# Unfolding the sub-keys from the query weights: queries and sub-key products for every tile

## The edit

The fold goes, with its units on TensorE and ScalarE, the store of its last eighth and GpSimd's wait for its end. Every tile now takes its queries (`queries`), copies them to SBUF on ScalarE and multiplies them with the sub-keys (`sub_scores`). The sub-keys are stored to DRAM once, and from tile 2 on 1024 KB of them are loaded for each tile, beside the last eighth of the query weights, which is now read from the input. The eight late projection units move to slots 1, 3, ... 15. VectorE clears `Zb`, which lies over the sub-keys, when tile 1's scores are taken. The tables are fitted to a ninth routing piece.

```diff
@@ tables
-TENSOR_AT[35], TENSOR_AT[48], TENSOR_AT[49], SCALAR_AT[39] = 70, 88, 89, 76
+TENSOR_AT[31], TENSOR_AT[35], TENSOR_AT[48], TENSOR_AT[49], SCALAR_AT[39] = 59, 70, 88, 89, 76
...
-    return {f"n{23 + i}": first + i // per_half for i in range(8)}
+    return {f"n{23 + i}": first + i // per_half for i in range(9)}
...
-             53, 55, 57, 59, 61, 63])
+             55, 57, 59, 60, 62, 63])
...
-FOLD_SLOT, FOLDS = 1, 2
...
-LATE_SLOTS = range(17, 25)
+LATE_SLOTS = range(1, 17, 2)
@@ views
-        qT = view(1024, 2 * PH, P)
         w_part = view(1024, 2 * PH * P)
+        qT_of = [view(1024, 2 * PH, P), view(4608, 2 * PH, P)]
+        keys_part = [view(6656, 12, NK), view(3072, 4, NK)]
...
+        def keys_for(t, hp):
+
+            if not streamed(t):
+                return turned_keys[:, hp, :]
+            return keys_part[0][:, hp, :] if hp < 12 else keys_part[1][:, hp - 12, :]
@@ SyncE
+                wq_last = w_query[0].rearrange("(k p) e -> k p e", p=P)[KD - 1]
+                sp.dma_start(keys_dram[:, :], ZH[:, 0:2 * PH * NK]).then_inc(k_stored, 16)
...
-                            sp.wait_ge(w_stored, 16)
                             sp.wait_ge(w_free, 1)
                             sp.sem_inc(w_free, -1)
-                            sp.dma_start(w_part, w_dram[:, :]).then_inc(w_in, 16)
+                            sp.dma_start(w_part, wq_last).then_inc(w_in, 16)
...
+                    if streamed(t):
+                        sp.wait_ge(k_stored, 16)
+                        sp.dma_start(keys_part[0].rearrange("p a n -> p (a n)"), keys_dram[:, 0:12 * NK]).then_inc(k_in, 16)
+                        sp.dma_start(keys_part[1].rearrange("p a n -> p (a n)"), keys_dram[:, 12 * NK:16 * NK]).then_inc(k_in, 16)
@@ GpSimd
-                pool.wait_ge(s_folded, 1)
-                pool.sem_inc(s_folded, -1)
-                nc.gpsimd.memset(Zb, 0.0).then_inc(g_zero, 1)
@@ TensorE
-                def queries(q):
+                def queries(q, t):
+
+                    if streamed(t) and q == 0:
+                        pe.wait_ge(w_in, 16)
+                        pe.sem_inc(w_in, -16)
                     for i in range(2 * q, 2 * q + 2):
                         o = banks[1 + i // 8][:, (i % 8) * P:(i % 8 + 1) * P]
                         for k in range(KD):
-                            last = nc.tensor.matmul(o, wq[:, k, i * P:(i + 1) * P], h1T[:, k, :], start=k == 0, stop=k == KD - 1)
+                            w = w_part if streamed(t) and k == KD - 1 else wq[:, k, :]
+                            last = nc.tensor.matmul(o, w[:, i * P:(i + 1) * P], h1T[:, k, :], start=k == 0, stop=k == KD - 1)
...
-                def sub_scores(half, s_ready):
+                def sub_scores(half, t):
+
+                    qT = qT_of[1 if streamed(t) else 0]
+                    pe.wait_ge(b_qT, 1)
+                    pe.sem_inc(b_qT, -1)
+                    if streamed(t) and half == 0:
+                        pe.wait_ge(k_in, 32)
+                        pe.sem_inc(k_in, -32)
                     for hp in range(8 * half, 8 * half + 8):
                         last = nc.tensor.matmul(banks[1 + half][:, (hp % 8) * P:(hp % 8 + 1) * P], qT[:, hp, :],
-                                                turned_keys[:, hp, :], start=True, stop=True)
-                    last.then_inc(s_ready, 1)
-
-                def route(i, from_dram):
-
-                    half, group = i % 2, i // 2
-                    o = banks[1 + group // 2][:, 512 * (group % 2):512 * (group % 2) + 512]
...
+                                                keys_for(t, hp), start=True, stop=True)
+                    last.then_inc(b_scores, 1)
...
-                        if folded:
-                            route(n - 23, streamed(t))
...
+                        queries(n - 23, t)
+                        if n == 28:
+                            sub_scores(0, t)
+                    elif n == 31:
+                        sub_scores(1, t)
...
-                turn_query(0)
                 for s in range(USEG):
                     at(TENSOR_AT, 2 * s, 1)
                     at(TENSOR_AT, 2 * s + 1, 1)
-                    if FOLD_SLOT <= s < FOLD_SLOT + 4 * PH // FOLDS:
-                        for u in range(FOLDS * (s - FOLD_SLOT), FOLDS * (s - FOLD_SLOT) + FOLDS):
-                            fold(u)
...
@@ ScalarE: pieces 26 and 30, for every tile
-                    elif n == 26 and not folded:
+                    elif n == 26:
                         act.wait_ge(b_q_ps, 1)
                         act.sem_inc(b_q_ps, -1)
                         nc.scalar.copy(flat(qT[:, 0:8, :]), banks[1][:, :]).then_inc(b_qT, 1)
...
@@ VectorE, after tile 0's dots
+                dve.wait_ge(b_scores, 2)
+                dve.sem_inc(b_scores, -2)
+                dve.wait_ge(k_stored, 16)
+                nc.vector.memset(Zb, 0.0).then_inc(g_zero, 1)
                 scale_gates()
```

More of the change, by code:

```diff
@@ L85 @@
 LATE_MIX = phase(list(range(7, 23)) + list(range(31, 37)),
-                 [1, 2, 4, 5, 7, 8, 10, 11, 12, 13, 15, 15, 16, 17, 18, 20, 25, 26, 27, 28, 29, 30])
-LATE_MIX_PE = tensor_phase(LATE_MIX, **route_phase(21, 2), n35=31)
+                 [1, 2, 4, 5, 7, 8, 10, 11, 12, 13, 15, 15, 16, 17, 18, 20, 26, 27, 28, 29, 30, 31])
+LATE_MIX_PE = tensor_phase(LATE_MIX, **route_phase(21, 2), n35=32)
 NEXT_MIX = phase(list(range(23)) + list(range(31, 37)),
                  [31, 33, 34, 35, 36, 37, 38, 39, 40, 41, 43, 44, 45, 46, 47, 48, 49, 51, 51, 53, 55, 56, 57,
-                  61, 61, 63, 63, 63, 63])
+                  62, 62, 63, 63, 63, 63])
 NEXT_MIX_PE = tensor_phase(NEXT_MIX, **route_phase(59, 2))
@@ L223, in build @@
         gates = sb("gates", [P, 2, T, BH])
-        w_dram = nc.dram_tensor("w_dram", (P, 2 * PH * P), fp32).ap()
+        keys_dram = nc.dram_tensor("keys_dram", (P, 2 * PH * NK), fp32).ap()
         wq = sb("wq", [P, KD, 2 * PH * P])
@@ L789, in build @@
         v_rows = [V[:, 0:4, :], V[:, 4:8, :], view(0, 4, D), view(4 * D, 4, D)]
-        turned_query = V[:, :, 512:640].rearrange("p (b k) n -> p b k n", b=2)
         norm_w = dots[:, 1, 0:1]
@@ L876, in build @@
         b_projected = sem("b_projected")
-        s_folded = sem("s_folded")
+        k_stored = sem("k_stored")
+        k_in = sem("k_in")
         b_q_ps = sem("b_q_ps")
         b_qT = sem("b_qT")
[L880 to L883, removed]
         g_u = [sem(f"g_u{k}") for k in range(NU)]
@@ L887, in build @@
         g_vfree = [sem(f"g_vfree{k}") for k in range(NRING)]
-        w_stored = sem("w_stored")
         w_free = sem("w_free")
@@ L1191, in queries, with piece @@
                         for k in range(KD):
-                            last = nc.tensor.matmul(o, wq[:, k, i * P:(i + 1) * P], h1T[:, k, :], start=k == 0, stop=k == KD - 1)
+                            w = w_part if streamed(t) and k == KD - 1 else wq[:, k, :]
+                            last = nc.tensor.matmul(o, w[:, i * P:(i + 1) * P], h1T[:, k, :], start=k == 0, stop=k == KD - 1)
                     if q % 4 == 3:
                         last.then_inc(b_q_ps, 1)
-                def sub_scores(half, s_ready):
+                def sub_scores(half, t):
[5 more added lines that the diff above has]
+                        pe.sem_inc(k_in, -32)
                     for hp in range(8 * half, 8 * half + 8):
                         last = nc.tensor.matmul(banks[1 + half][:, (hp % 8) * P:(hp % 8 + 1) * P], qT[:, hp, :],
-                                                turned_keys[:, hp, :], start=True, stop=True)
-                    last.then_inc(s_ready, 1)
-                def route(i, from_dram):
-                    half, group = i % 2, i // 2
-                    o = banks[1 + group // 2][:, 512 * (group % 2):512 * (group % 2) + 512]
[L1207 to L1216, removed]
+                                                keys_for(t, hp), start=True, stop=True)
+                    last.then_inc(b_scores, 1)
+                def piece(n, t):
                     if n == 0:
@@ L1357, in piece @@
                         pe.sem_inc(b_fexT_read, -1)
[L1359 to L1377, removed]
                 def turn_gates():
@@ L1458, in _ @@
                 for n in range(NPIECE):
-                    piece(n, 0, False)
+                    piece(n, 0)
                     for v in units_beside(n):
@@ L1464, in _ @@
                         pe.sem_inc(s_wq, -64)
-                pe.wait_ge(p_psfree[0], 1)
-                pe.wait_ge(p_psfree[1], 1)
-                turn_query(0)
                 for s in range(USEG):
@@ L1533, in level, with piece @@
                     nc.scalar.copy(flat(Pm), g[0]).then_inc(b_lvPs, 1)
-                def piece(n, t, folded=True):
+                def piece(n, t):
+                    qT = qT_of[1 if streamed(t) else 0]
                     if n == 0:
@@ L1602, in piece @@
```

(9 more changed lines are left out.)

## The computation

```python
def peer_sublayer(h, w_query, sub_keys, expert_u, expert_v):
    B, S, D = h.shape
    K = PEER_TOPK
    q = jnp.einsum('bsd,de->bse', h, w_query).reshape(B, S, PEER_HEADS, 2, PEER_QUERY_DIM // 2)
    scores = jnp.einsum('bshpd,hpnd->bshpn', q, sub_keys).astype(jnp.float32)
    s_top, i_top = lax.top_k(scores, K)
    ...
    def block(args):
        xt, et, gt = args
        u = jnp.take(expert_u, et, axis=0)
        act = jax.nn.gelu(jnp.einsum('tkd,td->tk', u, xt), approximate=False) * gt
        return jnp.einsum('tk,tkd->td', act, jnp.take(expert_v, et, axis=0))
    return lax.map(block, (xb, eb, gb)).reshape(B, S, D)
```

## Where the time went without the edit

| what | before |
|---|---|
| median of 3 runs | 3770.28 us (3745.96 to 3771.09) |
| profiled execution: own time, span | 3772.23 us, 3770.4 us |
| PE busy, DVE busy, ACT busy, POOL busy | 2217.8, 2158.2, 384.3, 2090.7 us |
| DMA, mean over the span | 1195.91 MB at 317 GB/s |
| first U gather, first V gather of tile 0 | 456.39 us, 726.93 us |
| fold on PE: turning the weights (L1363), products (L1375) | 22.6 us, 39.8 us |
| late projection units on PE (L402) | 49.2 us, between 624.66 and 697.21 us |
| folded products of tile 1 (L1212), start and length | 699.52 us, 27.71 us |
| load of the last eighth of the folded weights | 6 times 1024 KB |

### Profiler output for the unedited kernel

One profiled execution on the slowest core, in us unless ns is written; L12 is line 12 of the kernel. 1 busy time (PEld: TensorE's weight loads), 2 busy tenths in 40 slices (PEclk: granted clock), 3 DMA queues, 4 the chain that ended last, 5 costly groups with the idle time before them and its releaser, 6 DMA issues. The chain is left out here.

```text
span 3770.4 us, 34521 instructions
## 1 busy us (share of the span) xinstructions
PE 2217.8 (59%) x9905; PEld 1115.4 (30%) x9905; DVE 2158.2 (57%) x6670; ACT 384.3 (10%) x701; POOL 2090.7 (55%) x2079
## 2 busy tenths in 40 slices
PE   6899868757656655635664465555653334443455
PEld 4666555324233232213321242123211000100111
DVE  4333676565667776568755775677666554444300
ACT  3322132111010010001000100010000000000000
POOL 0000155545635566756666667656666676667664
PEclk9999988867767767766767776767775556566677
DMA  8423378977959899989998999989999999999997
GB/s 286 134 72 97 110 264 316 317 259 289 347 185 330 294 347 368 403 328 349 372 402 331 366 341 398 372 325 341 408 361 347 373 375 357 386 353 385 360 338 300
DMA packets 412548, 1195.91 MB, mean 317 GB/s; under 512 B 58993, under 2 KB 135106, under 8 KB 410434
## 3 DMA queue, kind: packets, MB, share of 16 engines
q0 software_dynamic: 294912, 1073.87, 75.4%
q1 hardware_dynamic: 39970, 75.66, 5.5%
q10 hardware_dynamic: 77472, 44.08, 4.0%
HBM read 1172.46 MB, written 21.00 MB: 317 GB/s over the span
## 5 line engine op out<-in xcount | busy, mean ns | idle before, releaser
L1019 POOL DMA_INDIRECT U<-in_expert_u,eidx x1024 | 1053.1, 1028 | 608.2 <-POOLq L1018 309.1
L2195 DVE CUSTOM_DVE_ANT_0 U<-U,h1c 128x512 f32<-128x512 f32 x1368 | 873.5, 690 | 465.1 <-DMA U<-in_expert_u,eidx 267.0
L1409 PE MATMUL bank<-V,ZH 128*32 128x512 f32 x3200 | 615.8, 853 | 660.0 <-DMA V<-in_expert_v,eidxT 485.2
L1028 POOL DMA_INDIRECT V<-in_expert_v,eidxT x704 | 711.1, 1010 | 408.6 <-POOLq L1026 204.8
L1409 PEld LDWEIGHTS bank<-V,ZH 128*32 128x32 f32 x3200 | 122.8, 138 | 1059.3 <-issue 1057.1
L2184 DVE CUSTOM_DVE_ANT_0 U<-U,h1c 128x1024 f32<-128x1024 f32 x256 | 303.2, 1224 | 61.7 <-DMA U<-in_expert_u,eidx 43.4
L320 PE MATMUL bank<-V,U 128*128 128x387 f32 (+2 forms) x928 | 272.0, 451 | 10.4 <-PEq L318 10.3
L1409 PE MATMUL bank<-arena,ZH 128*32 128x512 f32 x512 | 134.4, 1013 | 199.3 <-DMA arena<-in_expert_v,eidxT 119.9
L1050 POOL COPY eidx<-eidx_n 128x128 uint32<-128x128 uint32 x8 | 3.6, 453 | 405.3 <-POOLq L1049 405.3
L1212 PE MATMUL bank<-wq,arena 128*128 128x512 f32 x400 | 194.7, 635 | 30.0 <-issue 26.0
L320 PEld LDWEIGHTS bank<-V,U 128*128 128x128 f32 x928 | 175.4, 192 | 97.0 <-issue 17.0
(11 more groups left out here) (311 smaller groups left out, 3046.2 us busy)
## 6 DMA issues: line engine op xcount, KB each, us to landing
arena<-in_w_out SPq DMA_DIRECT2D x56, 512.0 KB
U<-in_w_in ACTq DMA_DIRECT2D x36, 512.0 KB, 3.6
U<-in_expert_u,eidx POOLq DMA_INDIRECT x1024
V<-in_expert_v,eidxT POOLq DMA_INDIRECT x800
raw<-proj_dram SPq DMA_DIRECT2D x8, 1344.0 KB
wq<-in_w_query SPq DMA_DIRECT2D x4, 2048.0 KB, 15.2
proj_dram<-U ACTq DMA_DIRECT2D x35, 192.0 KB
arena<-w_dram SPq DMA_DIRECT2D x6, 1024.0 KB
```

What stands on the lines that cost most here:

```text
L1019: pool.indirect_dma_start(U[:, c % NU, :], None, expert_u[0], rows(ap=eidx[:, e, c:c + 1], axis=0)).then_inc(g_u[c % NU], 16)
L1028: pool.indirect_dma_start(v_rows[r][:, c % 4, :], None, expert_v[0], rows(ap=eidxT[:, e, token:token + 1], axis=0)).then_inc(g_v[2 * r + c ...
L1409: last = nc.tensor.matmul(acc_ps[NSTEP * j:NSTEP * j + NSTEP, 512 * n:512 * n + 512], Zb[:, at - i:at - i + NSTEP], buf[j][:, 512 * n:512 ...
L2195: ins = nc.vector.tensor_tensor_reduce(out=U[:, c % NU, lo:lo + D // 2], in0=U[:, c % NU, lo:lo + D // 2], in1=rows[:, lo:lo + D // 2], sc ...
```

## Timing with the edit

Change in run time: +0.43%.

The changed kernel took 3790.3 us as the median of 33 runs (3761.94 to 3829.6), the kernel before 3773.0 us as the median of as many (3739.9 to 3796.39). The ratio is 1.0043, with a 95% interval of 1.0024 to 1.0062.

What follows compares the result with a forecast made beforehand. The prediction took the steady stage as bound by DMA (share 0.95), but in tile 0's U stage neither DMA nor an engine as full. It summed 30 us less and 20 more to 10 to 15 us faster, 3757 us, range 3712 to 3802.

Steps and rivals of the forecast that it cites:

- TensorE's work hardly changes: Every later tile: tile 0's queries 28.9 us and sub-key products 4.0 us, against about 30 us a tile for the folded product.
- some 10 us a tile more for small products: Every later tile, on TensorE: an estimate of what the small products may add at the granted clock of 0.71.
- most of this is hidden: Later tiles: the 10 us a tile would mostly not show, since TensorE was busy 219 of 400 us.
- The 17 us for bytes: Steady stage: 1 MB of sub-keys for each of six tiles, 6.3 MB at 360 GB/s, 17 us nearly all on the path.
- The gain: Tile 0's U stage, 624 to 697 us: most of GpSimd's three row-buffer waits taken back, about 30 us.
- The opposite way that was named: Later tiles: longer chain holds up weighted sums in the V ring, 5 to 10 us of each tile's gathers lost; about 3800 us.
- The store of the sub-keys: Ahead of tile 0's loads: storing the sub-keys to DRAM may cost 3 us.

## Looking back

### Why the prediction was wrong

The prediction was 3757 us, 10 to 15 us faster: 30 us gained in tile 0's U stage, 17 us lost to 6.3 MB more of DMA, 3 us lost to a store. (The terms add up to 10 us, 3760 us.) The kernel became 0.43% slower (3790.3 against 3773.0 us, interval 0.24 to 0.62%). The time lies inside the stated range, 3712 to 3802 us, and within the 1% that was given a chance of 0.56; the direction was wrong. The "four segments" below are the 1580.7 us of the kernel before from tile 2's to tile 6's first gathers, in which tiles 4 to 7 are mixed and routed.

- **The main cause of the loss is TensorE's routing as many small products.** The change takes 256 matrix instructions a tile of 128 columns, and 32 more for the sub-keys, where 64 of 512 columns had been. In the kernel before, with nothing altered but that the folded product is taken 128 columns at a time, the time rose by 1.03% (0.68 to 1.38%), and the four segments took 1621.3 us, of which some 11 us may be the slower chip of that run; the change has 1618.3 us there. The step of the prediction that failed is "TensorE's work hardly changes", with some 10 us a tile more for small products, and "most of this is hidden". The 10 us were about right: TensorE's busy time in the four segments rose from 892 to 931 us, 9.7 us a tile. That they are hidden was wrong. The prediction set the columns of queries and folded product against each other, and the columns are indeed the same. But it spread TensorE's time over a whole segment (219 of 400 us busy). The routing lies in one stretch of 46 us in which TensorE was busy for 40 us already, with a V sum in every slot.
- **How it reaches the end.** The stretch grew from 45 to 49 us to 57 to 70 us. TensorE idles between small products, and V sums behind a bunch of them are spread out (16 products over 5.9 us instead of 1.92 us). V buffers, of which there are two groups, come free later, GpSimd's waits for them in one stretch rise from 7.3 us (of 46) to 16.4 us (of 68), and DMA slows from 382 to 350 GB/s there; behind the longest row of gaps its share fell to 0.23 for 6 us. So a segment that is bound by DMA on average was bound by TensorE in this part. Compared at the same gather, 23 of the 37.6 us that the four segments lost arose from this stretch on. The other 14 us are not accounted for; 12.7 us, in part regained, were lost at the start of the first segment, while VectorE stood 19.59 us for tile 3's scores.
- **The 17 us for bytes were wrong too.** The same load and store added to the kernel before gave a ratio of 0.9979 (0.9948 to 1.0011), and the change without the load, which chooses other experts for tiles 2 to 7, was no faster (1.0067 to the kernel before). A DMA share of 0.95 over a segment still had room for 1 MB a tile.
- **The gain was sized rightly.** The U stage became 34.5 us shorter in the trace, and 21.7 to 34.5 us in four kernels with the same early slots. With the late units put back in slots 17 to 24 it was 14.9 us shorter; what their place adds lies between 6.8 us, against a run on the same chip, and 19.6 us. Nor is all of the gain kept up to tile 2's first gathers: the trace shown is 35.9 us ahead there, but tile 1's segment, which took 392.1 us before and 386.2 us here, took 396.0 to 413.3 us in the other three kernels with these early slots. What is left is spent again within the four segments (37.6 us more in the trace shown).
- **The opposite way that was named was near in time, by another path.** The prediction said that a longer chain of query, copy and sub-key product could hold up the V sums in the two-deep ring and cost 5 to 10 us of each tile, 3800 us. The V sums were held up, and the segments lost 15.2, 5.2, 16.0 and 1.2 us. But hardly by the chain: VectorE's standing for the scores of tiles 4 to 7, up to 18.71 us, could be removed by laying its maxima later, and the time stayed at 1.0050 times that of the kernel before. Copy and sub-key product add nothing that the segments show beyond the small products: on one chip the four segments took 1627.7 and 1614.3 us in two kernels that have them, and 1621.3 us with small products alone.
- **The store of the sub-keys** was put at 3 us. The first index copy came 4.6 us later in the change, but it varied from 452 to 460 us among all the kernels run, and the one with the latest (460.03 us) has no such store; this remains open.

Why TensorE idles is only argued. The queue of instruction loads moved 48 packets, 0.79 MB, in these four segments of the change and 38 packets, 0.62 MB, before, about 16 KB each, on the DMA engines that also carry the gathers. The Trainium skill, "Runtime: NRT & Kernel Launch", section "Instruction fetch mechanics", says that an engine refills its instruction memory in 16 KiB blocks by DMA and that this is mostly hidden. The packet size agrees. Whether it stays hidden under gathers no run here isolates: in the 13 us of gaps in tile 4's segment no such packet moved, the next came 2 us after the gaps, and other rows of gaps have no packet near them.

### What to carry to other kernels

Compare the work of an engine by the stretch in which it falls and by its number of instructions, not by columns and not by its share of a whole segment: here TensorE, at 55% on average, was at 87% where the change put four times the instructions. Before a product is moved from wide to narrow form, cut the existing one in the same way and time that alone. When an engine stands longer at a wait after a change, take the wait away in a separate run before you call it the cause.

### What the runs showed of the hardware

Small and wide products streamed at the same rate per column (16 of 128 columns in about 1.8 us, four of 512 in 1.8 us). But in the changed kernel bunches of small ones had gaps of 0.2 to 1.5 us between a few instructions each, for 13 us on end in one stretch, and in the kernel before with its products cut to 128 columns the gaps stood in the wide V sums behind the bunches (16 in 5.9 us instead of 1.92 us). VectorE showed such gaps too, 0.2 to 1.2 us between maxima of 0.3 us each, when these were laid later. And a load of 1 MB a tile through another queue cost nothing measurable in segments with a DMA share of 0.95 (ratio 0.9979).
